# Raw evacuation of the gated projections, with Sigmoid and Silu applied in place in batches

**Profiler page.** The page is one execution under the profiler, slowest core; times in us unless marked ns, Lnnn a source line. Parts: engine busy times, 40 slices in busy tenths (PEclk is TensorE's granted clock), DMA queues, the critical chain, the costliest instruction groups (busy, mean ns, idle before and its releaser), DMA issues.

```text
span 1214.8 us, 16346 instructions
## 1 busy us (share of the span) xinstructions
PE 1079.9 (89%) x6089; PEld 930.8 (77%) x6089; DVE 838.6 (69%) x1516; ACT 671.2 (55%) x1324; POOL 71.1 (6%) x46
## 2 busy tenths in 40 slices
PE   5789798769599999999988899999887889999887
PEld 4668686668588887787877888888766888888766
DVE  5566553456559999999975866686567766587654
ACT  5345374524378988788854487523335378633233
POOL 0100200000010101003000000100101000010100
PEclk9989798879689999999999999999898999999889
DMA  8522124304149999999964322332243322332220
GB/s 333 173 104 105 57 83 162 115 36 174 36 162 398 348 379 365 351 381 369 388 233 161 134 105 104 139 139 105 88 156 130 144 108 105 143 135 105 88 86 35
DMA packets 30034, 211.44 MB, mean 174 GB/s; under 512 B 3328, under 2 KB 3712, under 8 KB 4992
## 3 DMA queue, kind: packets, MB, share of 16 engines
q1 hardware_dynamic: 28368, 205.01, 45.1%
q10 hardware_dynamic: 1584, 5.34, 1.2%
HBM read 209.28 MB, written 1.05 MB: 173 GB/s over the span
## 4 chain that ended last, share of the span: by engine, by line
PE 59%; DVE 21%; ACT 9%; DMA 5%; issue 4%; POOL 2%; SPq 0%; DVEq 0%; POOLq 0%
PE ps L484 15%; PE ps L486 14%; PE ps L485 14%; DVE w_lo L383 9%; DMA ring<-in_panels 5%; PE ps L489 4%; PE ps L925 3%; ACT s_buf L1737 3%; PE ps L633 2%; ACT L1737 2%; POOL stat L395 2%; DVE gates L383 1%; PE ps L691 1%; DVE scr L383 1%; DVE op_lo L383 1%
## 5 line engine op out<-in xcount | busy, mean ns | idle before, releaser
L383 DVE TENSOR_TENSOR w_lo<-ring,w_hi 128x512 fp32r<-128x512 f32 x760 | 488.4, 700 | 201.0 <-ACT w_hi L1690 200.2
L1690 ACT ACTIVATE w_hi<-ring 128x512 fp32r<-128x512 f32 x760 | 424.8, 620 | 249.5 <-PE ps L486 216.2
L484 PE MATMUL ps<-w_hi,op_hi 128*128 128x512 f32 (+2 forms) x928 | 370.5, 399 | 21.6 <-DVE w_lo L383 13.4
L485 PE MATMUL ps<-w_lo,op_hi 128*128 128x512 f32 (+2 forms) x928 | 361.5, 390 | 0.0
L486 PE MATMUL ps<-w_hi,op_lo 128*128 128x512 f32 (+2 forms) x928 | 361.5, 390 | 0.0
L484 PEld LDWEIGHTS ps<-w_hi,op_hi 128*128 128x128 f32 x928 | 177.9, 192 | 63.3 <-DVE w_lo L383 22.2
L486 PEld LDWEIGHTS ps<-w_hi,op_lo 128*128 128x128 f32 x928 | 177.3, 191 | 36.4
L485 PEld LDWEIGHTS ps<-w_lo,op_hi 128*128 128x128 f32 x928 | 177.9, 192 | 32.0
L484 PE MATMUL ps<-op_hi,w_hi 128*128 128x256 f32 x448 | 134.5, 300 | 8.2 <-DVE op_lo L383 8.2
L485 PE MATMUL ps<-op_lo,w_hi 128*128 128x256 f32 x448 | 130.5, 291 | 0.0
L486 PE MATMUL ps<-op_hi,w_lo 128*128 128x256 f32 x448 | 130.2, 291 | 0.0
(11 more groups left out here) (226 smaller groups left out, 1059.1 us busy)
## 6 DMA issues: line engine op xcount, KB each, us to landing
ring<-in_panels SPq DMA_DIRECT2D x194, 1024.0 KB, 6.4
cst<-in_c ACTq DMA_DIRECT2D x1, 1219.0 KB, 5.3
buf_a<-in_pre ACTq DMA_DIRECT2D x2, 512.0 KB, 6.2
keys<-in_post ACTq DMA_DIRECT2D x2, 512.0 KB, 3.6
out<-x_tok SPq DMA_DIRECT2D x2, 512.0 KB, 2.6
cst<-in_c ACTq DMA_DIRECT2D x1, 960.0 KB, 7.0
x_tok<-in_x SPq DMA_DIRECT2D x1, 512.0 KB, 4.7
x_tok<-in_x ACTq DMA_DIRECT2D x1, 512.0 KB, 4.9
```

Source lines behind the costliest of these rows:

```text
L383: return V.tensor_tensor(o, a, b, op)
L484: T.matmul(o, l[0], r[0], start=start, stop=False)
L485: T.matmul(o, l[0], r[1], start=False, stop=False)
L1690: return A.activation(o, a, ACT.Copy, scale=scale)
```

**Old kernel.**

| | before |
|---|---|
| median of 3 runs | 1220.14 us (1219.16 to 1221.27) |
| the profiled execution | 1216.97 us |
| its span | 1214.8 us |
| TensorE matmuls busy | 1079.9 us (89%) |
| weight loads of TensorE | 930.8 us (77%) |
| VectorE busy | 838.6 us (69%) |
| ScalarE busy | 671.2 us (55%) |
| GpSimd busy | 71.1 us (6%) |
| mean granted clock of TensorE | 0.942 |

**Computes.**

```python
# first block: two gates over the two attention outputs
mix = jax.nn.sigmoid(g_a) * out_a + jax.nn.sigmoid(g_b) * out_b

# each of the two hybrid layers
proj = jnp.einsum('bsd,de->bse', h, w_in)
q_h, f_h, i_h, z_h, q_a, k_a, v_a, z_a = jnp.split(proj, SPLIT_POINTS, axis=-1)
# in hgrn2(q_h, f_h, i_h, lb):
qf = jax.nn.silu(q.astype(jnp.float32))
logf = jnp.logaddexp(jnp.log(jnp.maximum(lb, LB_FLOOR)),
                     jnp.log1p(-lb) + jax.nn.log_sigmoid(f_logit.astype(jnp.float32)))
k = -jnp.expm1(logf)
# outputs of the two halves
o_h = rms_norm_2(o_h, g_head).reshape(B, S, HG_WIDTH).astype(z_h.dtype) * jax.nn.silu(z_h)
o_a = sliding_window_attention(q_a, k_a, v_a, sinks).astype(z_a.dtype) * jax.nn.silu(z_a)
```

**Patch.** The gates of the first block, and q, f and z_a of each hybrid layer, are copied out of PSUM unchanged, where before the evacuation itself applied Sigmoid or Silu. The functions follow in place over SBUF in batches on ScalarE: the two gates in one activation of 2048 columns each (behind takes 38 and 41), q and f per half layer in three activations of 1024 columns (behind takes 18 and 26 of the layer), z_a in one of 2048 columns (behind take 33). The forget logits are evacuated once instead of twice, into K. The sixteen bound operations of VectorE per half layer stand together behind takes 19 and 27. The evacuation of z_h keeps its Silu.

```diff
--- before.py
+++ after.py
@@ -151,6 +151,8 @@
                      (25, None, None, 3), (26, 4, None, None), (28, 5, 4, None), (30, 6, 5, 4), (32, 7, 6, 5),
                      (34, 8, 7, 6), (36, 9, 8, 7), (38, 10, 9, 8), (40, 11, 10, 9), (41, None, 11, 10),
                      (42, None, None, 11)])
+    for take, n in ((38, 0), (41, 1)):
+        table.setdefault(take, []).append(("gate_on", n))
     for take, step in ((27, 0), (28, 1), (29, 2), (31, 3), (34, 4), (35, 5), (36, 6), (37, 7), (38, 8), (39, 9),
                        (40, 10), (41, 11), (43, 12)):
         table.setdefault(take, []).append(("compress", step))
@@ -163,7 +165,9 @@
     jobs = list(range(j0, j0 + SWA_PAIRS)) + [None, None]
     at_ticks(table, [(b + 12 + 2 * i, jobs[i], jobs[i - 1] if i > 0 else None, jobs[i - 2] if i > 1 else None)
                      for i in range(SWA_PAIRS + 2)])
-    table.setdefault(b + 33, []).append(("att_gate", l))
+    for take, name, arg in ((18, "qf_on", (l, 0)), (19, "qf_bound", (l, 0)), (26, "qf_on", (l, 1)), (27, "qf_bound", (l, 1)),
+                            (33, "za_on", l), (33, "att_gate", l)):
+        table.setdefault(b + take, []).append((name, arg))
     for lv in range(LEVELS):
         for j in range(2):
             table.setdefault(b + L_IH + 2 * lv + j, []).append(("level", (l, lv, j)))
@@ -343,7 +347,8 @@
         f_ld, f_T, f_x, f_mm, f_gate, f_hid, f_turn, f_hidT, f_w, f_add = (
             sem("full_" + n) for n in ("ld", "T", "x", "mm", "gate", "hid", "turn", "hidT", "w", "add"))
         roped, swa_T, swa_q, swa_k = sem("roped"), sem("swa_T"), sem("swa_q"), sem("swa_k")
-        f_sig, f_gate2 = sem("f_sig"), sem("f_ready")
+        qf_sig, qf_ready = sem("qf_sig"), sem("qf_ready")
+        gate_on, za_on = sem("gate_on"), sem("za_on")
         level_mm, level_qk, level_am, am_zero = sem("level_mm"), sem("level_qk"), sem("level_am"), sem("am_zero")
         cross_mm, crossed, hg_mm, hg_out = sem("cross_mm"), sem("crossed"), sem("hg_mm"), sem("hg_out")
         hg_gz, hg_ms, hg_rs, hg_done, att_done = (sem(n) for n in ("hg_gz", "hg_ms", "hg_rs", "hg_done", "att_done"))
@@ -909,9 +914,8 @@
             def level(arg):
                 l, lv, j = arg
                 if lv == 0:
-                    pe.wait_ge(out_free[0], OUT_L1 + OUT_L2 * l + 4 + 2 * j)
-                    pe.wait_ge(out_free[1], OUT_L1 + OUT_L2 * l + 4 + 2 * j)
-                    pe.wait_ge(f_gate2, 4 * l + 2 * j + 2)
+                    pe.wait_ge(qf_sig, 2 * l + j + 1)
+                    pe.wait_ge(qf_ready, 2 * l + j + 1)
                     pe.wait_ge(turn_out, L1_JOBS + SWA_PAIRS * (l + 1))
                     for n in range(8):
                         m = T.matmul(ps[:, 2 + 2 * j + n // 4, n % 4 * P:(n % 4 + 1) * P], k_of(j)[:, n * P:(n + 1) * P],
@@ -1476,13 +1480,24 @@
                 dve.wait_ge(swa_T, 5 * l + 5)
                 V.tensor_copy(keys[:, 0:S], ps[:, 2, 0:S]).then_inc(swa_k, 1)
 
+            def qf_bound(arg):
+                l, j = arg
+                dve.wait_ge(bounds, 3)
+                dve.wait_ge(qf_sig, 2 * l + j + 1)
+                for buf, add in ((FG, 8), (K, 16)):
+                    for h in range(4 * j, 4 * j + 4):
+                        c = slice(h * S, (h + 1) * S)
+                        m = ts(buf[:, c], buf[:, c], lay_of(l, PL_IN + h, PL_IN + h + 1),
+                               lay_of(l, PL_IN + add + h, PL_IN + add + h + 1), ALU.mult, ALU.add)
+                m.then_inc(qf_ready, 1)
+
             def level(arg):
                 l, lv, j = arg
                 q, k, f = q_of(j), k_of(j), FG[:, j * 1024:(j + 1) * 1024]
                 n0, n1 = 16 * l + 2 * (lv - 1) + j + 1, 16 * l + 2 * lv + j + 1
                 dve.wait_ge(level_mm, n1)
                 if lv == 0:
-                    dve.wait_ge(f_gate2, 4 * l + 2 * j + 2)
+                    dve.wait_ge(qf_ready, 2 * l + j + 1)
                     tt(q, q, f, ALU.mult).then_inc(level_qk, 1)
                 else:
                     m = 1 << (lv - 1)
@@ -1576,7 +1591,7 @@
 
             table = {"fox_norms": fox_norms, "fox_q": fox_q, "fox_k": fox_k_, "nsa_norms": nsa_norms,
                      "nsa_sides": nsa_sides, "scores_out": scores_out, "turn_out": turn_out_, "values_out": values_out,
-                     "compress": compress, "rope": rope, "swa_sides": swa_sides, "level": level, "head_norm": head_norm,
+                     "compress": compress, "rope": rope, "swa_sides": swa_sides, "qf_bound": qf_bound, "level": level, "head_norm": head_norm,
                      "att_turn": lambda l: back_los(l, 0), "hg_turn": lambda l: back_los(l, 1)}
 
             def behind(t):
@@ -1608,7 +1623,7 @@
                 feed(2 * t + AHEAD)
                 b = i % 2
                 g = [gates[:, (8 * n + 2 * i) * S:(8 * n + 2 * i + 2) * S] for n in range(2)]
-                dve.wait_ge(out_free[b], 7 + 2 * which + i // 2)
+                dve.wait_ge(gate_on, which + 1)
                 dve.wait_ge(taken, t + 1)
                 tt(g[which], ps[:, b, :], g[which], ALU.mult).then_inc(out_free[b], 1)
                 if which:
@@ -1647,21 +1662,6 @@
                         dve.wait_ge(tok_mm, tok + (6 if r == 37 else 7))
                         V.tensor_copy(zb3[:, 0, c:c + 512], ps[:, 0, :]).then_inc(out_free[0], 1)
                     behind(t)
-                    if L_QF <= r < L_ZA and (r - L_QF) % 8 in (5, 7):
-                        j, b = (r - L_QF) // 8, ((r - L_QF) % 8 - 5) // 2
-                        h0 = 4 * j + 2 * b
-                        dve.wait_ge(bounds, 3)
-                        dve.wait_ge(f_sig, 4 * l + 2 * j + b + 1)
-                        for i in range(2):
-                            c, h = slice((h0 + i) * S, (h0 + i + 1) * S), h0 + i
-                            ts(FG[:, c], FG[:, c], lay_of(l, PL_IN + h, PL_IN + h + 1), lay_of(l, PL_IN + 8 + h, PL_IN + 9 + h),
-                               ALU.mult, ALU.add)
-                        dve.wait_ge(out_free[b], OUT_L1 + OUT_L2 * l + 5 + 2 * j)
-                        for i in range(2):
-                            c, h = slice((h0 + i) * S, (h0 + i + 1) * S), h0 + i
-                            m = ts(K[:, c], K[:, c], lay_of(l, PL_IN + h, PL_IN + h + 1),
-                                   lay_of(l, PL_IN + 16 + h, PL_IN + 17 + h), ALU.mult, ALU.add)
-                        m.then_inc(f_gate2, 1)
                 t1 = t0 + L2_TAKES
                 y_sums(l, 0)
                 feed(2 * t1 + 3)
@@ -1739,6 +1739,26 @@
                 if job >= L1_JOBS:
                     i = A.activation(ex, ex, ACT.Exp)
                 i.then_inc(score_p, 1)
+
+            def gates_on(n):
+                for b in range(2):
+                    act.wait_ge(out_free[b], 8 + 2 * n)
+                g = gates[:, n * 2048:(n + 1) * 2048]
+                A.activation(g, g, ACT.Sigmoid).then_inc(gate_on, 1)
+
+            def silu_za(l):
+                for b in range(2):
+                    act.wait_ge(out_free[b], OUT_L1 + OUT_L2 * l + 9)
+                A.activation(scr[:, :], scr[:, :], ACT.Silu).then_inc(za_on, 1)
+
+            def qf_on(arg):
+                l, j = arg
+                for b in range(2):
+                    act.wait_ge(out_free[b], OUT_L1 + OUT_L2 * l + 5 + 2 * j)
+                c = slice(j * 1024, (j + 1) * 1024)
+                A.activation(FG[:, c], K[:, c], ACT.Sigmoid)
+                A.activation(K[:, c], K[:, c], ACT.Sigmoid, scale=-1.0)
+                A.activation(Q[:, c], Q[:, c], ACT.Silu).then_inc(qf_sig, 1)
 
             def turn_out_(job):
                 act.wait_ge(turn_mm, job + 1)
@@ -1881,7 +1901,8 @@
                     copy(hi3[:, 4 * c:4 * c + 4, a * P:(a + 1) * P],
                          ps[:, 4 + 2 * a + c, :].rearrange("p (k t) -> p k t", k=4)).then_inc(pre_hi, 1)
 
-            table = {"fox_q": fox_q, "fox_k": fox_k_, "nsa_norms": nsa_norms, "scores_out": scores_out,
+            table = {"fox_q": fox_q, "fox_k": fox_k_, "nsa_norms": nsa_norms, "gate_on": gates_on,
+                     "za_on": silu_za, "qf_on": qf_on, "scores_out": scores_out,
                      "turn_out": turn_out_, "compress": compress, "cross": cross, "hgrn_values": hgrn_values,
                      "att_turn": lambda l: back_his(l, 0), "hg_turn": lambda l: back_his(l, 1)}
 
@@ -1915,7 +1936,7 @@
                 if f:
                     c = (4 * n + 2 * b) * S
                     act.wait_ge(taken, t + 1)
-                    A.activation(gates[:, c:c + 512], ps[:, b, :], ACT.Sigmoid).then_inc(out_free[b], 1)
+                    copy(gates[:, c:c + 512], ps[:, b, :]).then_inc(out_free[b], 1)
                 behind(t)
             for t in range(T_UP, T_OUT):
                 which, i = divmod(t - T_UP, 4)
@@ -1963,13 +1984,15 @@
                         b = n // 2 % 2
                         c = (4 * j + 2 * b) * S
                         act.wait_ge(taken, t + 1)
```

(19 more changed lines are left out.)

**Effect.** New time over old: 1.0149, so slower.

The kernel after takes 1237.38 us (median of four, 1232.74 to 1243.96), the kernel before beside it 1219.65 us (1217.41 to 1221.27): 1.0149 times as long, 95% interval 1.0122 to 1.0175. The profiled execution took 1237.57 us, its span is 1235.4 us. The profiled execution of the kernel before was 2.7 us quicker than its median, so the two profiles lie 20.6 us apart where the medians lie 17.7 us apart.

The account below looks back on a forecast made before the run. TensorE's takes were held to bound the kernel (89% of the span). Net 2 us per layer, 4 in two, perhaps 1 lost, plus 1 to 2 in the first block: about 5 off 1220.1; predicted 1215.5 us, 1210.5 to 1219.5.

Parts of the forecast that it names:

- ScalarE is not the bottleneck: Whole kernel: TensorE's takes bound it at 89% of the span; ScalarE matters only where TensorE waits for a softmax.
- table loads go: ScalarE at Exp, forget sigmoid, gates, q and z_a: about 23 loads go, near 30 us, nearly all hidden work.
- seven short waits per layer before the turns: Second-block layers, 6.1 us in all: about five of seven waits lose 0.9 us each, 4.5 us per layer.
- The batch behind take 18: Each hybrid layer: 5.7 us of functions and loads against 3.1 us free, so the next chain starts 2.5 us late.
- The batch behind take 26: Each hybrid layer: nothing to evacuate behind it, so nearly hidden; no size given.
- The batch of z_a: Hybrid layers: no separate term; z_a's loads were counted, and nearly all of the ScalarE work was called hidden.
- The first block: Gate stretch: four waits before turns, 2.2 us in all, were to give a gain of 1 to 2 us.
- strongest case for a loss: Layers: both batches and VectorE's burst each delay a turn 3 us or more, 9 us per layer; about 1227; slower 0.07.
- That burst of sixteen operations: VectorE in the layers: sixteen bound operations in one burst perhaps lose 1 us of the 4 us gained.

**Why the prediction was wrong.**

The prediction was 1215.5 us, 5 us faster than before, with 7% for slower. The kernel became 1.49% slower, 1237.4 against 1219.7 us.

**The main cause.** Batches of functions on ScalarE stand in its program order ahead of work that TensorE waits for soon after. In each hybrid layer two of them, of q and f, hold ScalarE for 5.6 us and one, of z_a, for 3.2 us; TensorE then pauses three times for about 3 us, and its granted clock falls to one half for 3.4 or 6.8 us around each pause. A layer becomes 11.9 us longer: about 5.5 us are idle time of TensorE, and nearly all the rest is what 14.9 us more of work at half clock cost, some 6.9 us (an estimate from the distance of matmuls' starts, 0.427 us in place of 0.227 for 128x512). With z_a taken out of the batches the kernel took 1229.4 us; with the q and f batches also moved behind the last softmax, 1215.8 us, 0.32% faster than before. A hold of the q and f batches' length in the old kernel, with nothing else changed, took 1245.9 us. So the batches' places make the loss; that the clock's part goes with the pauses is seen in the traces, not set by itself in any run.

**ScalarE is not the bottleneck, and table loads go: right, and worth what was forecast.** At the places concerned 32 loads went where about 23 were foreseen; with the batches' own the trace has 31 for 49, and ScalarE's busy time fell by 10.2 us. Of seven short waits per layer before the turns (TensorE's transposes behind a softmax) five went, 4.5 us, as forecast.

**The batch behind take 18: about the right size.** The prediction had the next chain start 2.5 us late; measured were pauses of 0.6 and 3.03 us in place of one of 0.5 us. But it got there by ScalarE's idle time alone. Part of the delay goes through VectorE, which waits 5.42 us for w_hi, ScalarE's copy of a weight piece; the subtraction from it stands in VectorE's program ahead of the softmax statistics, and the Exp then waits 1.35 us for these. That nine pieces are prepared ahead of need does not help, since VectorE works through its program in order. A hold of 2.3 us in the old kernel, which left ScalarE idle for 0.44 us before the next evacuation, still made TensorE wait 1.3 and 1.6 us before two turns per layer, in place of 0.5 us and nothing, and the kernel took 1229.7 us. So the near hit of this term is in part luck.

**The batch behind take 26, "nearly hidden": wrong.** There is nothing to evacuate behind it, but the next Exp and VectorE's statistics are there all the same: 0.98 and 3.04 us of pauses, where TensorE had not waited before.

**The batch of z_a: left out of the sum.** It was taken for hidden work. A table load and 1.91 us of Silu come ahead of the w_hi copies and of GpSimd's multiplication; VectorE stood 5.19 us and was then slowed from 1.27 to 5.33 us for two subtractions while GpSimd worked. The multiplication had this effect in the old kernel too (5.36 us), without a pause over 0.5 us; coming later and on top of the wait for w_hi it made one of 2.9 us. With z_a through Silu again this pause was 0.49 us. The Trainium skill ("SBUF — State Buffer", section "Who interferes with whom") has a VectorE instruction with two SBUF inputs contend with a GpSimd instruction that reads SBUF; the two durations agree with it.

**The first block: 1 to 2 us forecast, none measured.** Its four waits of 2.2 us in all are unchanged to 0.1 us. At two of these turns the load of Exp's table stayed; at the other two it went, and the Exp waited for VectorE's statistics in its place (1.31 and 1.91 us, where it had waited for them 0 and 0.61 us) and started as late as before. The step that failed is that a wait in the same stretch as a load was taken to be made by the load. At 346 us the two kernels were within 0.3 us of each other.

**The clock: no term at all.** It is the largest thing that the sum lacked: some 6.9 us per layer, against 4.0 us of pauses at the batch behind take 26 and 2.4 us more at that of z_a. The old kernel ran its softmax takes at full clock throughout with waits of up to 1.1 us; nothing in the sum asked what happens to the clock when such waits grow to 3 us. The idle time alone, 5.5 us in each of two layers, would have brought about 1231 us (an estimate: 1219.7 and twice 5.5). The prediction's strongest case for a loss, turns held up by 3 us or more at both batches and at VectorE's burst of bound operations, came to 1227 us; the pause at z_a and the clock were not in it.

**Other reasons.** That burst of sixteen operations was named as a risk. With batches and bursts moved together behind the last softmax the kernel was 0.25% slower than before; with z_a through Silu again, the batches cut in two and one burst per layer still among the softmax takes it was as fast as before (1219.4 us); and without any burst a hold alone made it 2.2% slower. So the burst is not the main cause. What it costs in its place right behind a whole batch was not measured by itself. What of the clock stays open: pauses of 1.3 and 1.6 us were followed by half clock in one kernel, and pauses of 1.3 to 1.9 us in another were not.

**What to carry to other kernels.**

A batch on an engine that has spare time is free only if it is shorter than the slack of every chain behind it in program order, that of the engines that wait for its other outputs included: find who waits for the instructions right behind the batch, not how idle its engine is. The same functions that took 1229.4 us in batches of 5.6 us took 1219.4 us cut into 3.4 and 2.3 us, no faster than before the change. Where the bottleneck is TensorE at full clock, price each new pause by its length and by a possible stretch at half clock, here 3.4 or 6.8 us at a time at a loss of 0.44 to 0.48 us for each microsecond of work in it.

**What the runs showed of the hardware.**

- In the kernel with the hold of 2.3 us, dips of 3.4 us began within 1.1 us of pauses of 1.28 and 1.56 us. The pause of 3.67 us at the start of each layer had a dip in one layer of the kernel before and none in the other. So in these traces a dip can't be told from one pause's length, and a dip can begin before the pause has ended, as in the kernel after at 759.6 us in a pause of 3.04 us that ended at 761.8 us.
- Half clock did not quite double the time of matmuls in a row: those of 128x256 started 0.213 us apart in place of 0.120, those of 128x512 0.427 in place of 0.227.
- Eight kernels' layers of 234 to 248 us come down to 210.2 to 211.8 us once TensorE's idle time and 0.46 of its working time at half clock are taken off. In these kernels the two could simply be added.
